# Weighing a pair's probability blocks in one run, moving half a query projection, and copying each unit's last turned block on ScalarE

## The chip, the cores and the metric

The kernel runs on 1 core of a Trainium2 chip. The metric is device time in microseconds (us), one launch, median of several runs. TensorE (PE in the profile, its weight loads PEld) multiplies; VectorE (DVE), ScalarE (ACT) and GpSimd (POOL) compute on data elsewhere; the engines run their own queues in order and meet only through semaphores.

## The reference, cut to what matters

One encoder layer over two sequences of 512 tokens, 1024 wide. The changed part is the windowed attention:

```
logits = einsum(q_blk, k_blk) * scale + bias        # 128 queries against up to 384 keys
m      = max(max(logits), sink)
p      = exp(logits - m)
denom  = sum(p) + exp(sink - m)
out    = einsum(p / denom, v_blk)                   # 8 query heads on 2 key heads
```

Ahead of it stand the input layer norm, the projections to queries, keys, values and a Fourier branch; behind it the output projection `w_o`, a residual and layer norm, a gated convolutional FFN (most of the time) and a last layer norm. All is float32; every large product is made of three matmuls on high and low parts (`mm3`, L792 to L794).

## The kernel before

The kernel is written straight on the engines: each engine has one program, written out by hand in its order, and waits on counting semaphores. Nothing else sets the order.

**Units and pairs.** Attention has 16 units (`unit(n)`, L63): a block of 128 queries of one sequence, for one of the two key heads, with its four query heads (j = 0 to 3). Two neighbouring units, 2e and 2e+1, share the query block and sequence: pair e, eight of them. A block sees two or three key blocks: units 0, 1, 4, 5 and 12 to 15 have two, the other eight have three.

**What a unit goes through.** PE makes the scores of each head (`scores`, L998 and L999, two matmuls into one of three PSUM banks; a bank is free again when DVE has read the scores three heads back). DVE adds the bias and takes the maximum (`logits`, L1510). ACT takes the exponential (`exp`, L2098). POOL divides all four heads by the denominator (`normalise`: a power at L710, four multiplications at L713, then a small write of the sink column for a later unit, L695). PE transposes the probabilities, one key block at a time, four heads to a block (`turn_probs`, L1021, into PSUM banks 3, 4 and 5). A copy takes each turned block to SBUF tile `pT`: DVE the first two (`probs_out`, L1518), ACT the third, where there is one (`probs_third`, a copy recorded at L1912). PE then multiplies with the values (`weigh_pair`, L1042). Each of these matmuls, two to a block and key head pair, leaves two rows in the trace, so that a key block of a pair shows as x4. ACT and DVE take the pair's result out of PSUM in a high and low part (`attn_high`: `mah` and the square `sqa`, L2113; `attn_low`: `mal`, L1298), and POOL adds squares up (`attn_squares`, L721 and L723).

**The unit loop.** Every engine has a loop over n = 0 to 15 that mixes stages of different units. PE, in unit n: scores of unit n+2 and transposes of unit n in turn, then at its end a part of the weighing. In an even unit n it weighs all but the last key block of pair n/2-1, in the odd unit after it the last key block. At its first transposes of unit n PE waits for POOL's division of unit n and for the copies of unit n-1 out of the same banks. DVE, in unit n: the four `logits` of unit n+2, in odd units from 5 on `attn_low`, in units 4, 5, 11 and 13 a low part of the weights `wol` (`wo_low`, L1529), and last the copies of unit n. ACT, in unit n: the `exp` of unit n+2, with the third block's copy behind the third of them; `attn_high` at the end of even units from 4 on; in unit 15 four high parts of weights (`wo_high`, L2119). POOL: `normalise` of unit n+2, `attn_squares` behind the odd ones from 7 on, and once, behind unit 2, a power over eight numbers (`rf`, L732).

**Around the loop.** The query, key and value projections are run as `project(j, h)` in halves h = 0 and 1; the last, `project(11, ...)`, has its first half ahead of the loop and its second at the start of unit 1, with its ACT part (`proj_high`) and DVE part (`proj_low`, L1354) in unit 1 as well. In front of the loop PE also sums squares of the Fourier branch (L977). From unit 14 on, PE runs the first tiles of the output projection (`out_four`) between units; behind unit 15 come `out_four(2)`, `out_attn(0)`, the attention's square sums (`attn_square_sums`, L1085, which need all of POOL's sums) and the rest.

Of the kernel before, what the change touches and what calls it, by code (L numbers as in the profile page):

```python
# [36 lines left out]
UNITS = NSEQ * TB * KV  # L37
# [22 lines left out]
PAIRS = ((0, 0), (1, 0), (0, 1), (1, 1), (2, 0), (2, 1), (3, 0), (3, 1))  # L60


def unit(n):  # L63

    return (*PAIRS[n // 2], n % 2)
# [9 lines left out]
def key_blocks(blk):  # L75
    return [kb for kb in (blk - 1, blk, blk + 1) if 0 <= kb < TB]


def pt_before(n):
    return sum(len(key_blocks(unit(v)[0])) for v in range(n))  # L80


def thirds_before(n):

    return sum(1 for v in range(n) if len(key_blocks(unit(v)[0])) == 3)


def qk_count(j):
# [86 lines left out]
def build(nc, x_prompt, x_sample, ln_in_g, ln_in_b, rel_table, w_in, attn_sink, w_fourier, g_attn,  # L175
# [171 lines left out]
    with ExitStack() as ctx:  # L347
        ps = ctx.enter_context(nc.psum_tensor("ps", [P, 8, 512], F32))

        def sem(name):  # L350
            return ctx.enter_context(nc.semaphore(name))
# [30 lines left out]
            "bf_done", "X_hi_done", "X_lo_done", "s1_ps", "f_hi", "f_lo", "s2_ps", "odd_out", "four_out", "mf_lo", "sq_done", "sqf_done", "ss_ps",  # L382
            "var_mix", "rstd_mix")]

        s_ps, logit_done, sink_set, ex_done, p_ready, pt_ps, pt_out, pt_third, pv_done, o_sq, o_lo, sqa_done = [
            sem(n) for n in ("s_ps", "logit_done", "sink_set", "ex_done", "p_ready", "pt_ps", "pt_out", "pt_third", "pv_done", "o_sq",
                             "o_lo", "sqa_done")]

        wo_hi, wo_lo, wf_ps, wa_ps, w_free, gb_ready, xn_ready, x0_ready, x1T_ps, y1_done, x1_lo = [sem(n) for n in (
# [399 lines left out]
        def _(pe):  # L789
# [181 lines left out]
            def four_square_sums():  # L971
                pe.wait_ge(sqf_done, 6)
                pe.wait_ge(four_out, 3 * 7)
                pe.wait_ge(const_set, 3)
                for t in range(TT):
                    q = t % TB * P
                    last = pe.matmul(ps[:, 6, t:t + 1], sqN[:, t // TB, q:q + P], ones[:], start=True, stop=True)  # L977
                last.then_inc(ss_ps, 1)
# [21 lines left out]

            def turned(n, i):

                if i < 2:
                    pe.wait_ge(pt_out, 2 * n + i + 1)
                else:
                    pe.wait_ge(pt_third, thirds_before(n + 1))

            def turn_probs(n, i):
                if i == 0:
                    pe.wait_ge(p_ready, 4 * n + 4)  # L1010
                    if n == 0:
                        pe.wait_ge(qk_lo, qk_count(10))
                        pe.wait_ge(four_out, 3 * 8)
                if i < 2 and n:
                    turned(n - 1, i)
                elif i == 2 and thirds_before(n):
                    pe.wait_ge(pt_third, thirds_before(n))
                if n == 2 and i == 2:
                    pe.wait_ge(qk_lo, 12)
                for j in range(GRP):  # L1020
                    last = pe.transpose(ps[:, 3 + i, j * P:(j + 1) * P], prob[:, n % 3, j, 1 + i * P:1 + (i + 1) * P], ident[:])  # L1021
                last.then_inc(pt_ps, 1)

            def weigh_pair(e, blocks):


                blk, b = PAIRS[e]
                kbs = key_blocks(blk)
                if e == 0:
                    pe.wait_ge(vz_out, 2)  # L1030
                    pe.wait_ge(var_mix, 1)
                elif e == 1:
                    pe.wait_ge(mf_lo, 8)
                    pe.wait_ge(sq_done, 8)
                elif blocks[0] == 0:
                    pe.wait_ge(o_sq, e - 1)
                    pe.wait_ge(o_lo, e - 1)
                for i in blocks:
                    turned(2 * e + 1, i)
                    for kv in range(KV):  # L1040
                        n, rows = 2 * e + kv, slice(kv * HD, (kv + 1) * HD)
                        last = pe.matmul(ps[rows, 6 + e % 2, :], vz[b][:, kbs[i], rows], pT[n % 4 // 2][:, n % 2, i, :],  # L1042
                                         start=i == 0, stop=i == len(kbs) - 1)
                if blocks[-1] == len(kbs) - 1:
                    last.then_inc(pv_done, 1)

            def out_four(g):
                t, h = GROUPS[g]
                b, tok = t // TB, slice(t % TB * P, (t % TB + 1) * P)
                if g == 0:  # L1050
                    pe.wait_ge(pt_third, thirds_before(12))
                elif g == 1:
                    pe.wait_ge(logit_done, 63)
                elif g == 2:
                    pe.wait_ge(logit_done, 64)
                else:
                    pe.wait_ge(w_free, max(g - 2, 2))
                for k in range(4):
                    pe.wait_ge(wo_lo, 8 * h + k + 1)
                    last = mm3(ps[:, four_bank(g), :], mfh[b][:, k, tok], mfl[b][:, k, tok], woh[2 * h][:, k, :], wol[2 * h][:, k, :],  # L1060
                               k == 0, k == 3)
                last.then_inc(wf_ps, 1)

            def out_attn(g):
                t, h = GROUPS[g]
                b, tok = t // TB, slice(t % TB * P, (t % TB + 1) * P)
                if g < 3:
                    pe.wait_ge(pt_out, 2 * UNITS)
                    pe.wait_ge(logit_done, 64)
                    pe.wait_ge(o_lo, PAIRS.index((t % TB, b)) + 1)  # L1070
                elif g == 3:
                    pe.wait_ge(o_lo, 8)
                for k in range(4):
                    pe.wait_ge(wo_lo, 8 * h + 4 + k + 1)
                    last = mm3(ps[:, attn_bank(g), :], mah[b][:, k, tok], mal[b][:, k, tok], woh[2 * h + 1][:, k, :], wol[2 * h + 1][:, k, :],
                               k == 0, k == 3)
                last.then_inc(wa_ps, 1)
# [43 lines left out]
            scores(1, 3)  # L1121
            project(11, 0)
            four_square_sums()

            for n in range(UNITS):
                if n == 1:
                    project(11, 1)
                if n >= UNITS - 2:
                    out_four(n - UNITS + 2)
                for j in range(GRP):  # L1130
                    if n + 2 < UNITS:
                        scores(n + 2, j)
                    if 1 <= j <= len(key_blocks(unit(n)[0])):
                        turn_probs(n, j - 1)
                if n >= 2:
                    blocks = range(len(key_blocks(PAIRS[n // 2 - 1][0])))
                    weigh_pair(n // 2 - 1, blocks[-1:] if n % 2 else blocks[:-1])
            weigh_pair(UNITS // 2 - 1, range(2))
            out_four(2)
            out_attn(0)  # L1140
            attn_square_sums()
# [152 lines left out]
        def _(dve):  # L1294
# [253 lines left out]
            for n in range(UNITS):  # L1548
                for j in range(GRP):
                    if n + 2 < UNITS and j < 2:  # L1550
                        logits(n + 2, j)
                    if n == 1 and j == 1:
                        proj_low(11)
                    if n + 2 < UNITS and j == 1:
                        logits(n + 2, 2)
                        logits(n + 2, 3)
                    if j == 1 and n >= 5 and n % 2:
                        attn_low((n - 5) // 2)
                    if j == 1 and n - 1 in WO_UNITS:
                        wo_low(0, WO_UNITS.index(n - 1))  # L1560
                    if 1 <= j <= 2:
                        probs_out(n, j - 1)
                if n == UNITS - 1:
                    for k in range(4):
                        wo_low(1, k)
                    attn_low(UNITS // 2 - 2)
# [342 lines left out]
        def _(act):  # L1909
# [188 lines left out]
                act.activation(prob[:, n % 3, j, 0:1 + width], prob[:, n % 3, j, 0:1 + width], ACT.Exp, bias=negm[:, n % 3, j:j + 1], scale=-1.0,  # L2098
                               accum_out=rowsum[:, n % 3, j:j + 1]).then_inc(ex_done, 1)

            def probs_third(n):
                act.wait_ge(pt_ps, pt_before(n) + 3)
                if n >= 4:
                    act.wait_ge(pv_done, (n - 4) // 2 + 1)
                copy(pT[n % 4 // 2][:, n % 2, 2, :], ps[:, 5, :], pt_third)

            def attn_high(e):
                blk, b = PAIRS[e]
# [19 lines left out]
            exp(1, 2)  # L2128
            exp(1, 3)
            for n in range(UNITS):  # L2130
                if n == 1:
                    proj_high(11)
                for j in range(GRP):
                    if n + 2 < UNITS:
                        exp(n + 2, j)
                    if j == 2 and len(key_blocks(unit(n)[0])) == 3:
                        probs_third(n)
                if n >= 4 and n % 2 == 0:
                    attn_high(n // 2 - 2)
                if n in WO_UNITS:  # L2140
                    wo_high(0, WO_UNITS.index(n))
                elif n == UNITS - 1:
                    for k in range(4):
                        wo_high(1, k)
                    attn_high(UNITS // 2 - 2)
# [246 lines left out]
```

## Time and profile before

| | us |
|---|---|
| median of 3 runs | 962.35 (962.32 to 962.85) |
| the profiled execution, its own time | 963.37 |
| its span, first to last instruction | 961.6 |
| PE busy | 944.0 (98%) |
| DVE busy | 786.2 (82%) |
| ACT busy | 471.7 (49%) |
| POOL busy | 282.2 (29%) |
| mean granted TensorE clock | 0.998 of full |

The first column of a row is the start, the second the length. The unit loop stands between 152.9 and 222 us of the span. A busy share of the whole span is a mean over very different stages; for the changed part the rows of those 70 us are to be read, above all where an engine starts late and what released it. PE rows overlap their neighbours, since matmuls are pipelined: the distance from one start to the next is what a matmul costs its engine.

### The profile page before, as it was taken

Reading aid. Unit: us, or ns where it says so; the run is one execution under the profiler, and the core shown is the slowest. Engines: PE = TensorE matmul, PEld = TensorE weight load, DVE = VectorE, ACT = ScalarE, POOL = GpSimd, SP = SyncE. Lnnn points to the kernel's source line nnn. Section 1 sums busy time; section 2 is a strip of 40 time slices with the busy share of each in tenths; the row PEclk is TensorE's granted clock in tenths of the full one; section 3 lists DMA queues with packets and bytes.
Section 4 is the critical chain, followed back from the end, with each engine's and each line's share of the span. In section 5 each row is a group of like instructions: output and inputs, shape, how many; then the busy total and the mean of one; then the engine's idle time right before and its main releaser. Section 6 shows DMA issues by size and latency. Waiting matters only on the chain.

```text
span 961.6 us, 12084 instructions
## 1 busy us (share of the span) xinstructions
PE 944.0 (98%) x4402; PEld 773.6 (80%) x4402; DVE 786.2 (82%) x1147; ACT 471.7 (49%) x706; POOL 282.2 (29%) x257
## 2 busy tenths in 40 slices
PE   7999999999999999999999999999999999999996
PEld 6888887667888788888888888888888888888885
DVE  5666488987886899889798888898888699977798
ACT  5575467868014664554455445445545754333200
POOL 2300327993940000010010001100000199990032
PEclk9999999999999999999999999999999999999999
DMA  8245153928031136365555464654527886564212
GB/s 312 83 87 175 22 132 136 304 45 305 10 144 43 67 91 160 79 164 132 121 142 134 100 172 100 142 148 105 153 66 262 339 340 232 190 229 171 96 66 109
DMA packets 110811, 142.06 MB, mean 148 GB/s; under 512 B 21164, under 2 KB 72320, under 8 KB 110753
## 3 DMA queue, kind: packets, MB, share of 16 engines
q1 hardware_dynamic: 104352, 129.69, 40.6%
q0 software_dynamic: 5184, 9.44, 7.2%
q10 hardware_dynamic: 1216, 2.17, 0.7%
q8 instruction: 35, 0.57, 0.2%
q14 instruction: 24, 0.19, 0.1%
HBM read 112.18 MB, written 47.97 MB: 167 GB/s over the span
## 4 chain that ended last, share of the span: by engine, by line
PE 93%; DVE 4%; issue 2%; DMA 1%; ACT 0%; POOL 0%; SPq 0%; DVEq 0%
PE ps L792 28%; PE ps L794 28%; PE ps L793 28%; PE ps L1042 2%; PE ps L1021 2%; DVE bn L1301 1%; DVE acc L1862 1%; PE ps L998 1%; PE ps L1154 1%; PE ps L999 1%; DMA acc<-in_x_prompt 1%; PE ps L827 1%; DVE pT L1518 0%; DVE prob L1510 0%; DVE mv L1305 0%
## 5 line engine op out<-in xcount | busy, mean ns | idle before, releaser
L792 PE MATMUL ps<-db_hi,ga_hi 128*128 128x512 f32 x252 | 98.0, 389 | 0.0
L793 PE MATMUL ps<-db_lo,ga_hi 128*128 128x512 f32 x252 | 98.0, 389 | 0.0
L794 PE MATMUL ps<-db_hi,ga_lo 128*128 128x512 f32 x252 | 98.0, 389 | 0.0
L792 PE MATMUL ps<-x1h,wa_hi 128*128 128x512 f32 x192 | 75.6, 394 | 0.0
L794 PE MATMUL ps<-x1h,w_lo 128*128 128x512 f32 x192 | 74.8, 389 | 0.0
L2220 ACT ACTIVATE hc<-U,taps 128x512 f32<-128x512 f32 x60 | 48.7, 813 | 53.1 <-DVE U L1697 41.5
L793 PE MATMUL ps<-x1l,wa_hi 128*128 128x512 f32 x192 | 74.7, 389 | 0.0
L737 POOL TENSOR_TENSOR acc<-acc,gain_bc 128x1024 f32<-128x1024 f32 x12 | 40.5, 3374 | 84.6 <-ACT bias_bc L1912 84.6
L2225 ACT ACTIVATE hc<-hc 128x512 f32<-128x512 f32 x44 | 27.9, 633 | 71.3 <-DVE hc L1714 71.3
L1912 ACT ACTIVATE ga_hi<-ga_raw 128x1536 fp32r<-128x1536 f32 x21 | 31.3, 1490 | 62.0 <-DMA db_raw<-in_w_down 28.8
L1298 DVE TENSOR_TENSOR ga_lo<-ga_raw,ga_hi 128x1536 fp32r<-128x1536 f32 x21 | 48.5, 2310 | 9.9 <-ACT ga_hi L1912 9.9
L793 PEld LDWEIGHTS ps<-db_lo,ga_hi 128*128 128x128 f32 x252 | 47.3, 188 | 9.9
L794 PEld LDWEIGHTS ps<-db_hi,ga_lo 128*128 128x128 f32 x252 | 47.3, 188 | 9.8
L792 PEld LDWEIGHTS ps<-db_hi,ga_hi 128*128 128x128 f32 x252 | 47.3, 188 | 9.8
L1298 DVE TENSOR_TENSOR w_lo<-w_raw,wa_hi 128x512 fp32r<-128x512 f32 (+1 forms) x64 | 54.9, 884 | 0.0
L1912 ACT ACTIVATE wa_hi<-w_raw 128x1024 fp32r<-128x1024 f32 x44 | 46.4, 1062 | 15.8 <-DVE w_raw L1615 15.4
L764 POOL DMA_DIRECT2D ts_scratch<-ts_scratch x9 | 7.3, 812 | 154.6 <-DVE gated L1724 154.6
L760 POOL DMA_DIRECT2D ts_scratch<-in_w_down x9 | 7.6, 842 | 143.8 <-DVE gated L1726 143.8
L1912 ACT ACTIVATE U<-ps 128x512 f32<-128x512 f32 x60 | 35.6, 594 | 25.2 <-PE ps L794 25.1
L1710 DVE SCALAR_TENSOR_TENSOR hc<-U,taps,hc 128x511 f32<-128x511 f32 x60 | 43.2, 748 | 5.5 <-ACT hc L2220 5.5
L1714 DVE SCALAR_TENSOR_TENSOR hc<-U,taps,hc 128x511 f32<-128x511 f32 x60 | 43.3, 749 | 1.4
L794 PEld LDWEIGHTS ps<-x1h,w_lo 128*128 128x128 f32 x192 | 36.0, 188 | 7.5
(314 smaller groups left out, 2892.5 us busy)
## 6 DMA issues: line engine op xcount, KB each, us to landing
w_raw<-in_w_up SPq DMA_DIRECT2D x44, 512.0 KB, 4.9
ga_raw<-gs_scratch SPq DMA_DIRECT2D x21, 768.0 KB, 4.6
ts_scratch<-in_w_down SPq DMA_DIRECT2D x12, 768.0 KB, 14.9
gs_scratch<-gsum SPq DMA_DIRECT2D x9, 1024.0 KB, 4.5
db_raw<-ts_scratch SPq DMA_DIRECT2D x12, 768.0 KB, 6.2
db_raw<-in_w_down SPq DMA_DIRECT2D x9, 768.0 KB, 6.5
ts_scratch<-in_w_down POOLq DMA_DIRECT2D x18, 256.0 KB, 5.1
gs_scratch<-gated SPq DMA_DIRECT2D x9, 512.0 KB
```

The costliest lines, as they stand in the source:

```text
L737: chain.mark(pool.tensor_tensor(dst, dst, gain_bc[:], ALU.mult))
L792: pe.matmul(out, whi, xhi, start=start, stop=False, skip_group_check=onto)
L793: pe.matmul(out, whi, xlo, start=False, stop=False, skip_group_check=onto)
L794: return pe.matmul(out, wlo, xhi, start=False, stop=stop, skip_group_check=onto)
L1021: last = pe.transpose(ps[:, 3 + i, j * P:(j + 1) * P], prob[:, n % 3, j, 1 + i * P:1 + (i + 1) * P], ident[:])
L1042: last = pe.matmul(ps[rows, 6 + e % 2, :], vz[b][:, kbs[i], rows], pT[n % 4 // 2][:, n % 2, i, :], start=i == 0, stop=i == len(kbs) - 1)
L1298: dve.tensor_tensor(out, full, f32(hi), ALU.subtract).then_inc(done, 1)
L1710: chain.mark(dve.scalar_tensor_tensor(out=hc[:, part, b, 1:SEQ], in0=src[:, 0:SEQ - 1], scalar=tap(v, part, 0), in1=hc[:, part, b, 1:SEQ], ...
L1714: dve.scalar_tensor_tensor(out=hc[:, part, b, 0:SEQ - 1], in0=src[:, 1:SEQ], scalar=tap(v, part, 1), in1=hc[:, part, b, 0:SEQ - 1], op0=AL ...
L1912: ins = act.activation(out, in_, ACT.Copy, scale=scale) if scale != 1.0 else act.activation(out, in_, ACT.Copy)
L2220: act.activation(hc[:, part, b, :], src, ACT.Identity, bias=taps[:, 1, col + 2 * FT:col + 2 * FT + 1], scale=taps[:, 0, col + 2 * FT:col + ...
L2225: act.activation(hc[:, 0, b, :], hc[:, 0, b, :], ACT.Gelu).then_inc(gelu_done, 1)
```

## The change

Three things are moved, and no arithmetic changes.

1. `weigh_pair(e)` takes all key blocks of a pair in one run, at the end of the even unit 2e+2. The part at the end of the odd unit is gone.
2. `project(11, 1)` stands ahead of the unit loop, its ACT and DVE parts in unit 0 (on DVE between the second and third `logits`).
3. ACT copies the last turned block of every unit (`probs_last`), not just third ones; DVE copies the others. So DVE has 24 such copies for 32, ACT 16 for 8. Waits on the copies are counted anew.

```
             def turned(n, i):
-                if i < 2:
-                    pe.wait_ge(pt_out, 2 * n + i + 1)
-                else:
-                    pe.wait_ge(pt_third, thirds_before(n + 1))
+                if i < len(key_blocks(unit(n)[0])) - 1:
+                    pe.wait_ge(pt_out, firsts_before(n) + i + 1)
+                else:
+                    pe.wait_ge(pt_last, n + 1)
...
-            def weigh_pair(e, blocks):
+            def weigh_pair(e):
...
-                elif blocks[0] == 0:
+                else:
                     pe.wait_ge(o_sq, e - 1)
                     pe.wait_ge(o_lo, e - 1)
-                for i in blocks:
+                for i in range(len(kbs)):
...
             four_square_sums()
+            project(11, 1)
 
             for n in range(UNITS):
-                if n == 1:
-                    project(11, 1)
...
-                if n >= 2:
-                    blocks = range(len(key_blocks(PAIRS[n // 2 - 1][0])))
-                    weigh_pair(n // 2 - 1, blocks[-1:] if n % 2 else blocks[:-1])
-            weigh_pair(UNITS // 2 - 1, range(2))
+                if n >= 2 and n % 2 == 0:
+                    weigh_pair(n // 2 - 1)
+            weigh_pair(UNITS // 2 - 1)
...
-                    if n == 1 and j == 1:
+                    if n == 0 and j == 1:
                         proj_low(11)
...
-                    if 1 <= j <= 2:
+                    if 1 <= j < len(key_blocks(unit(n)[0])):
                         probs_out(n, j - 1)
...
-            def probs_third(n):
-                act.wait_ge(pt_ps, pt_before(n) + 3)
+            def probs_last(n):
+                i = len(key_blocks(unit(n)[0])) - 1
+                act.wait_ge(pt_ps, pt_before(n + 1))
                 if n >= 4:
                     act.wait_ge(pv_done, (n - 4) // 2 + 1)
-                copy(pT[n % 4 // 2][:, n % 2, 2, :], ps[:, 5, :], pt_third)
+                copy(pT[n % 4 // 2][:, n % 2, i, :], ps[:, 3 + i, :], pt_last)
...
-                if n == 1:
+                if n == 0:
                     proj_high(11)
                 for j in range(GRP):
                     if n + 2 < UNITS:
                         exp(n + 2, j)
-                    if j == 2 and len(key_blocks(unit(n)[0])) == 3:
-                        probs_third(n)
+                    if j == 2:
+                        probs_last(n)
```

How the instructions stand. PE, the end of the even unit 6 and the start of unit 7, before (the rows with `pT` are the weighing, those with `ident` the transposes):

```order
L1021 MATMUL ps<-ident,prob 128x128 x4
L1042 MATMUL ps<-pT_137,vz_132 64x512 x4
L998 MATMUL ps<-kh_130,q_129 128x384
L999 MATMUL ps<-kl_131,q_129 128x384
L998 MATMUL ps<-kh_130,q_129 128x384
```

and now:

```order
L1020 MATMUL ps<-ident,prob 128x128 x4
L1041 MATMUL ps<-pT_137,vz_132 64x512 x6
L998 MATMUL ps<-kh_130,q_129 128x384
L999 MATMUL ps<-kl_131,q_129 128x384
L998 MATMUL ps<-kh_130,q_129 128x384
```

The last key block has come into the even unit. PE, the end of the odd unit 7 up to the first transposes of unit 8, before:

```order
L998 MATMUL ps<-kh_130,q_129 128x384
L999 MATMUL ps<-kl_131,q_129 128x384
L1021 MATMUL ps<-ident,prob 128x128 x4
L1042 MATMUL ps<-pT_137,vz_132 64x512 x2
L998 MATMUL ps<-kh_125,q_123 128x256
L999 MATMUL ps<-kl_126,q_123 128x256
L998 MATMUL ps<-kh_125,q_123 128x256
```

and now:

```order
L998 MATMUL ps<-kh_130,q_129 128x384
L999 MATMUL ps<-kl_131,q_129 128x384
L1020 MATMUL ps<-ident,prob 128x128 x4
L998 MATMUL ps<-kh_125,q_123 128x256
L999 MATMUL ps<-kl_126,q_123 128x256
L998 MATMUL ps<-kh_125,q_123 128x256
L999 MATMUL ps<-kl_126,q_123 128x256
L1020 MATMUL ps<-ident,prob 128x128 x4
```

Nothing but four score matmuls stands between the last transposes of unit 7 and the first of unit 8. DVE in unit 0, before (`prob,negm` are the logits, the pT row the two copies of the unit):

```order
L1510 ISA prob,negm<-ps,bias_134,nsink_66 128x384
L1510 ISA negm 128x1
L1510 ISA prob,negm<-ps,bias_134,nsink_66 128x384
L1510 ISA negm 128x1
L1510 ISA prob,negm<-ps,bias_134,nsink_66 128x384
L1510 ISA negm 128x1
L1510 ISA prob,negm<-ps,bias_134,nsink_66 128x384
L1510 ISA negm 128x1
L1518 TENSOR_SCALAR pT_136<-ps 128x512 x2
```

and now:

```order
L1507 ISA prob,negm<-ps,bias_134,nsink_66 128x384
L1507 ISA negm 128x1
L1507 ISA prob,negm<-ps,bias_134,nsink_66 128x384
L1507 ISA negm 128x1
L1351 SCALAR_TENSOR_TENSOR q_128<-ps,q_128 64x512
L1351 SCALAR_TENSOR_TENSOR q_129<-ps,q_129 64x512
L1507 ISA prob,negm<-ps,bias_134,nsink_66 128x384
L1507 ISA negm 128x1
L1507 ISA prob,negm<-ps,bias_134,nsink_66 128x384
L1507 ISA negm 128x1
L1515 TENSOR_SCALAR pT_136<-ps 128x512
```

The low part of the projection stands between the logits of one unit, and one copy is gone. ACT in units 0 and 1, before:

```order
L1912 ACTIVATE q_128<-ps 64x512
L1912 ACTIVATE q_129<-ps 64x512
L2098 ACTIVATE prob,rowsum<-prob,negm 128x385 x4
L2098 ACTIVATE prob,rowsum<-prob,negm 128x257 x3
L1912 ACTIVATE pT_137<-ps 128x512
```

and now:

```order
L1909 ACTIVATE q_128<-ps 64x512
L1909 ACTIVATE q_129<-ps 64x512
L2095 ACTIVATE prob,rowsum<-prob,negm 128x385 x3
L1909 ACTIVATE pT_136<-ps 128x512
L2095 ACTIVATE prob,rowsum<-prob,negm 128x385 x4
L1909 ACTIVATE pT_136<-ps 128x512
```

A copy now stands ahead of the last exponential of each unit with two key blocks too. POOL's and SyncE's orders are unchanged.

## Rows read from the trace of the kernel before

**Rows 1.** Busy time by stage: stretch, us, PE, PEld, DVE, ACT, POOL, clock, DMA.

```profile
222.00:330.00 108.00, 107.97 (x510) 88.13 (x511) 80.76 (x117) 44.27 (x58) 43.60 (x25) 1.00 0.31 107
```

**Rows 2.** Timeline of PE, unit 7: start, us, instruction, count, [idle before <-releaser].

```profile
184.40 0.42 PE L998 MATMUL ps<-kh,q 128*128 128x384 f32 x1
...
185.36 1.08 PE L1042 MATMUL ps<-pT,vz 128*64 128x512 f32 x4
186.37 0.44 PE L998 MATMUL ps<-kh,q 128*128 128x384 f32 x1
...
187.17 0.60 PE L1021 MATMUL ps<-ident,prob 128*128 128x128 f32 x4
```

**Rows 3.** Timeline of DVE: the copies of units 5 and 7.

```profile
178.47 1.28 DVE L1518 TENSOR_SCALAR pT<-ps 128x512 f32<-128x512 f32 x2
...
186.18 1.28 DVE L1518 TENSOR_SCALAR pT<-ps 128x512 f32<-128x512 f32 x2
```

**Rows 4.** Timeline of PE: last scores in units 5 and 11, next first transposes.

```profile
176.03 0.42 PE L998 MATMUL ps<-kh,q 128*128 128x384 f32 x1
...
179.30 0.63 PE L1021 MATMUL ps<-ident,prob 128*128 128x128 f32 x4 [0.76 <-DVE pT L1518]
...
201.09 0.36 PE L998 MATMUL ps<-kh,q 128*128 128x256 f32 x1
...
204.18 0.63 PE L1021 MATMUL ps<-ident,prob 128*128 128x128 f32 x4 [0.49 <-DVE pT L1518]
```

**Rows 5.** Timeline of PE: start of the loop, and first transposes of unit 4.

```profile
152.90 0.43 PE L998 MATMUL ps<-kh,q 128*128 128x384 f32 x1
...
155.28 0.40 PE L792 MATMUL ps<-xh,st_hi 128*128 128x512 f32 x1
...
158.01 0.33 PE L998 MATMUL ps<-kh,q 128*128 128x384 f32 x1
...
170.53 0.60 PE L1021 MATMUL ps<-ident,prob 128*128 128x128 f32 x4
```

**Rows 6.** Timelines of DVE and ACT: last logits and exponential of unit 2, a copy.

```profile
155.48 0.62 DVE L1510 CUSTOM_DVE_ANT_0 prob<-ps,bias,nsink 128x384 f32<-128x384 f32 x1 [0.16 <-PE ps L999]
...
159.86 1.39 DVE L1354 SCALAR_TENSOR_TENSOR q<-ps,q 64x512 fp32r<-64x512 f32 x2
...
156.14 0.62 ACT L2098 ACTIVATE prob<-prob,negm 128x385 f32<-128x385 f32 x1
...
182.13 0.58 ACT L1912 ACTIVATE pT<-ps 128x512 f32<-128x512 f32 x1
```

**Rows 7.** Timeline of POOL: units 2 to 4.

```profile
156.96 1.01 POOL L710 TENSOR_TENSOR rden<-rowsum,one_neg 128x4 f32<-128x4 f32 x1
...
160.48 1.65 POOL L732 TENSOR_TENSOR rf<-vf,half_neg 128x8 f32<-128x8 f32 x1
163.33 1.01 POOL L710 TENSOR_TENSOR rden<-rowsum,one_neg 128x4 f32<-128x4 f32 x1 [1.20 <-ACT prob L2098]
...
167.98 1.85 POOL L713 TENSOR_SCALAR prob<-prob,rden 128x256 f32<-128x256 f32 x4
```

**Rows 8.** Timelines of PE, DVE and ACT: behind the transposes of unit 15.

```profile
218.24 1.04 PE L1021 MATMUL ps<-ident,prob 128*128 128x128 f32 x8
219.20 2.79 PE L1042 MATMUL ps<-pT,vz 128*64 128x512 f32 x12
...
218.87 1.29 DVE L1518 TENSOR_SCALAR pT<-ps 128x512 f32<-128x512 f32 x2 [1.58 <-PE ps L1021]
...
217.69 2.56 ACT L2119 ACTIVATE woh0A<-wor0A,vec 128x512 fp32r<-128x512 f32 x4 [1.12 <-DMA wor0A<-in_w_o]
```

**Rows 9.** Timelines of POOL and DVE: two sums of squares, and `wol` beside one.

```profile
216.64 0.75 POOL L721 TENSOR_TENSOR sqa<-sqa 128x256 f32<-128x256 f32 x1 [0.71 <-ACT sqa L2113]
...
221.49 1.25 POOL L721 TENSOR_TENSOR sqa<-sqa 128x256 f32<-128x256 f32 x1 [3.56 <-ACT sqa L2113]
...
220.08 3.22 DVE L1529 SCALAR_TENSOR_TENSOR wol0A<-wor0A,vec,woh0A 128x512 fp32r<-128x512 f32 x4
```

More of the change, by code:

```diff
@@ L80, in pt_before, with firsts_before @@
     return sum(len(key_blocks(unit(v)[0])) for v in range(n))
-def thirds_before(n):
-    return sum(1 for v in range(n) if len(key_blocks(unit(v)[0])) == 3)
+def firsts_before(n):
+    return pt_before(n) - n
 def qk_count(j):
@@ L383, in build @@
             "var_mix", "rstd_mix")]
-        s_ps, logit_done, sink_set, ex_done, p_ready, pt_ps, pt_out, pt_third, pv_done, o_sq, o_lo, sqa_done = [
-            sem(n) for n in ("s_ps", "logit_done", "sink_set", "ex_done", "p_ready", "pt_ps", "pt_out", "pt_third", "pv_done", "o_sq",
+        s_ps, logit_done, sink_set, ex_done, p_ready, pt_ps, pt_out, pt_last, pv_done, o_sq, o_lo, sqa_done = [
+            sem(n) for n in ("s_ps", "logit_done", "sink_set", "ex_done", "p_ready", "pt_ps", "pt_out", "pt_last", "pv_done", "o_sq",
                              "o_lo", "sqa_done")]
@@ L1013, in turn_probs @@
                         pe.wait_ge(four_out, 3 * 8)
[L1014 to L1017, printed above, removed]
+                before = [v for v in range(n) if i < len(key_blocks(unit(v)[0]))]
+                if before:
+                    turned(before[-1], i)
                 if n == 2 and i == 2:
@@ L1043, in weigh_pair @@
                                          start=i == 0, stop=i == len(kbs) - 1)
-                if blocks[-1] == len(kbs) - 1:
-                    last.then_inc(pv_done, 1)
+                last.then_inc(pv_done, 1)
             def out_four(g):
@@ L1050, in out_four @@
                 if g == 0:
-                    pe.wait_ge(pt_third, thirds_before(12))
+                    pe.wait_ge(pt_last, 12)
                 elif g == 1:
@@ L1067, in out_attn @@
                 if g < 3:
-                    pe.wait_ge(pt_out, 2 * UNITS)
+                    pe.wait_ge(pt_out, firsts_before(UNITS))
+                    pe.wait_ge(pt_last, UNITS)
                     pe.wait_ge(logit_done, 64)
```

## The prediction, made before the changed kernel was run

> **What bounds the kernel now.** I read the page first: PE, the busiest engine by far, is hardly ever idle over the span. Then busy time by stage: behind the unit loop PE is busy 107.97 of 108 us [rows 1], and no row there, nor up to the last stage, shows PE waiting. So whatever PE gains or loses in the loop reaches the end one for one, and the question is how long PE takes from 152.9 to 222 us. Last I went through the timelines of the loop, engine by engine, since there PE is released by others, and looked at what a wait of PE follows. Three of its first transposes start late behind a DVE copy; two of them are in rows 4, 0.76 and 0.49 us.
>
> The reader is to see one interval, from the last scores of an odd unit n to the first transposes of unit n+1. In unit 7 it is 187.17 - 184.40 = 2.77 us [rows 2]. On DVE these scores start a chain: last logits, `mal`, the first copy, which begins at 186.18 [rows 3]. In unit 5 PE starts 179.30 - 178.47 = 0.83 us behind the begin of its copy [rows 3, 4]. So in unit 7 the chain was done at 186.18 + 0.83 = 187.01, a chain of 2.61 us, and PE came 0.16 us after it. In units 5 and 11, where `wol` stands in the chain too, it is 3.27 and 3.09 us, and PE waited for it [rows 4]. The chain and PE are thus level, and what keeps PE busy while the chain runs is the odd unit's weighing: 186.37 - 185.36 = 1.01 us [rows 2].
>
> **Part 1, the weighing in one run.** A row of it costs (2.79 - 1.08) / 8 = 0.214 us [rows 2, 8], a key block (x4) 0.86, so a run has 0.15 us of its own. Six runs go, which is 0.9 us of PE. But the moved block no longer lies beside the DVE chain. None of the copies that went to ACT is in that chain: it ends with the first copy of the odd unit, which stays on DVE. So the interval keeps its length while the even unit ahead of it grows by 0.86 us:
> - units 4 and 5: 3.27 us stays, +0.86.
> - units 6 and 7: 2.77 becomes 2.61, +0.86 - 0.16 = +0.70.
> - units 8 and 9: the same order as in 6 and 7, with a little less PE work in the interval; I take a value between the others, +0.8.
> - units 10 and 11: 3.09 us stays, +0.86.
> - units 12 and 13: behind unit 13 stands `out_four(0)`, which covers the chain: +0.86 - 1.01 = -0.15.
> - unit 14 takes a block more, +0.86. At the end pair 7 used to start 0.96 us behind the transposes of unit 15 with pair 6's last block as cover, and was done at 0.96 + 12 x 0.214 + 0.15 = 3.68. Now it needs the copy: DVE starts 218.87 - 218.24 = 0.63 us after them, takes 0.65, PE follows 0.18 later, 1.46 in all, and 8 x 0.214 + 0.15 = 1.86 more is 3.32 [rows 8]. Together +0.86 - 0.36 = +0.50.
>
> Waits added: none of new kind. `pv_done` comes a unit earlier for pairs 0 to 6, so ACT's and DVE's waits on it ease.
>
> **Part 2, the projection half.** It costs PE 158.01 - 155.28 = 2.73 us in either place [rows 5]. In front of the loop it delays the scores of unit 2 by that much, and with them the whole circle scores, logits, exponential, division. On DVE its low part now stands between these logits, 1.39 us; on ACT the copy of unit 0 stands ahead of the last exponential, 0.58; DVE had 0.16 us of idle time to give [rows 6]. So the last exponential of unit 2 is late by 2.73 + 1.39 + 0.58 - 0.16 = 4.54 us, and POOL starts its division at 156.96 + 4.5 = 161.5. POOL then has, without a pause, that division and `rf`, 160.48 + 1.65 - 156.96 = 5.17 us, and the divisions of units 3 and 4, 167.98 + 1.85 - 163.33 = 6.50 us [rows 7]: done at 173.13. PE's first transposes of unit 4 wait for it, at 173.2 against 170.53 [rows 5], **+2.7**. PE's own work up to there is 0.15 us less, and DVE's 1.2 us less, so neither comes later than POOL. From below: DVE used to stand idle while PE ran the half inside the loop, and the new order fills that hole, so that with a POOL that kept up the term would be 0. From above, each of the three divisions might lose what a POOL instruction loses in rows 9, 0.5 us: 4.2.
>
> **Part 3, the copies.** Eight copies of 0.65 us leave DVE and cost ACT 0.58 each [rows 6, 8]. On DVE they stood behind the copy that PE waits for, so this gives PE nothing by itself. On ACT each delays the last exponential of a unit by up to 0.58. In the middle of the loop a pair of units becomes 0.7 to 0.86 us longer for PE and not for POOL, which gives more than the 0.58 back, so I take 0; the bound is four units (4, 5, 12, 13) of 0.58, 2.3. At the end it makes ACT late: `wo_high` for four weights, 2.56 us, stood before the transposes' end and now waits for them and the copy. Counted from the start of unit 15's transposes, ACT is done with these at 1.7 + 2.56 = 4.3, with pair 6's two reads (0.58 each, an estimate by the copy) at 5.4, POOL's sums of squares (0.75, and about 0.5 for the second, half as wide) at 6.7, ACT's second square at 7.3, POOL at 8.6. PE comes for the square sums at 3.32 + 24 matmuls of 2.73 / 12, 8.8. So nothing waits, by 0.2 us. If the sums take 1.25 instead of 0.75 and the short ones grow alike, PE waits 1.5 us [rows 9]. I take 0, because the slow one ran beside DVE's `wol` instructions (220.08 to 223.30) and the fast one did not, and now the four `wol` behind the four `wo_high` are over at 4.3 + 0.8 = 5.1.
>
> The Trainium skill, page "SBUF — State Buffer", section "Who interferes with whom", says that a DVE instruction with two SBUF inputs contends with a GpSimd instruction that reads SBUF, and one with at most one does not. `wol` has two (`wor`, `woh`), and rows 9 agree. By that rule the term is 0; without it, were POOL slow at the loop's end for another reason, it would be +1.5.
>
> **The sum.** 2.7 + 0.86 + 0.70 + 0.8 + 0.86 - 0.15 + 0.50 = 6.27 us. The profiled execution took 963.37 us with a span of 961.6; its like would take 969.6. The median of the runs is 1.0 lower, 962.35, and the forecast is 962.35 + 6.27 = **968.6**.
>
> **The rivals.**
> - *Faster: PE is the bound and the chains are short enough.* Place: the interval behind odd units. PE alone would need 2.77 - 1.01 = 1.76 us there. If DVE's chain, freed of copies ahead of it, took under 1.76 us, PE would save the 0.9 us of run starts and lose its old waits, 0.76 + 0.49: -2.15, 960.2. Against it: the chain in unit 7 is 2.61 us of DVE work and two hand-overs, with none of the removed copies in it.
> - *The start costs nothing.* POOL catches up, or PE's later waits swallow its delay; only part 1 acts: 6.27 - 2.7 = 3.6, 965.9. For it: POOL stood idle 1.2 us before unit 3 [rows 7]. Against it: that pause lies behind `rf`, and the new delay is larger.
> - *Within 0.2%.* The start costs 2.7, but the intervals behind odd units are shortened by DVE having its other work done earlier, so that they grow PE by nothing and the 2.15 us of the rival above come off: +0.55, 962.9. The same argument stands against it.
> - *More.* ACT's copies reach POOL and PE (2.3) or the square sums are late (1.5): 970.1 to 972.4.
>
> **How the numbers follow.** Chances: forecast 0.74, with its own range from 966.9 to 970.2 (the start between 1 and 3.5, the square sums up to 0.8); start free 0.10; within 0.2% 0.06; faster 0.04; more 0.06. The range should leave out 0.2: it starts at 965.5, which takes in the rival without the start, and ends at 970.5. 0.2% is 1.9 us, about what a measurement of this kernel can tell from no change. The faster case lands at 960.2, just beyond it, so faster gets 0.03, same 0.08 and slower 0.89.
>
> **What would show it.** After: PE rows of the weighing in 8 runs (x8 or x12). PE idle ahead of the first transposes of units 6, 8, 10 and 12, released by DVE's pT copy, of some 1.8 (0.76 and the 1.01 that went), 0.85 (2.61 less 2.77 - 1.01), 1 and 1.5 (0.49 + 1.01) us. POOL's division of unit 2 near 161.5 and PE idle ahead of the first transposes of units 2 and 3 behind POOL; unit 4's near 173.2. 24 copies on DVE, 16 on ACT. `out_four(2)` at about 219.20 + 2.73 + 6.3 = 228.2 [rows 8], and the rest of the span shifted alike. The prediction is wrong if PE shows no idle time there, if the copies ahead of units 6 to 12 start less than 1.8 us behind the last scores, if later stages give the shift back, or if the granted clock falls below 1.00 in the loop.

## The result

| | median, us | ratio to before | 95% interval |
|---|---|---|---|
| before | 963.0 (962.32 to 964.48, 6 runs) | | |
| changed | 969.38 (968.28 to 970.76, 6 runs) | 1.0065 | 1.0052 to 1.0078 |

The changed kernel is slower by 6.3 us (0.65%, interval 5.0 to 7.5). The forecast was 968.6, 6.27 over the runs then known; the range 965.5 to 970.5 holds the result. The profiled execution took 969.54 us, span 967.7 against 961.6.

First the page of the changed kernel: busy us, share and instructions (as rows of before, the table above).

```profile
PE 943.4 (97%) x4402; PEld 775.0 (80%) x4402; DVE 782.9 (81%) x1139; ACT 475.2 (49%) x714; POOL 277.7 (29%) x257
```

PE does the same work (944.0 before), DVE has eight instructions fewer and ACT eight more. The time is in waits. The waits from 150 to 238 us, first one row of the kernel before, then the changed kernel: who waited for whom, us in total, times, longest.

```profile
PE ps L1021 <- DVE pT L1518: 2.0, 3, 0.8
```

```profile
PE ps L1020 <- DVE pT L1515: 6.2, 5, 2.0
...
PE ps L1020 <- POOL prob L713: 2.0, 1, 2.0
...
PEld ps L1084 <- POOL sqA L723: 0.2, 1, 0.2
```

PE's transposes wait 6.2 us for DVE's copies, in five places, where it was 2.0 us in three, and once for POOL. That the 6.2 is close to the 6.3 us of the result is chance. The last row is a weight load, which lies beside running matmuls. All waits in PE's rows of the loop come to 9.6 us, for 3.0 before. Here they stand in PE's timeline (start, us, instruction, count, [idle before <-releaser]); it answers to [rows 2, 4, 5, 8].

```profile
150.67 1.84 PE L977 MATMUL ps<-ones,sqN 128*128 128x1 f32 x16
...
159.08 0.44 PE L998 MATMUL ps<-kh,q 128*128 128x384 f32 x1 [1.06 <-DVE negm L1507]
...
160.31 0.63 PE L1020 MATMUL ps<-ident,prob 128*128 128x128 f32 x4 [0.61 <-DVE pT L1515]
...
164.51 0.85 PE L1020 MATMUL ps<-ident,prob 128*128 128x128 f32 x4 [1.95 <-POOL prob L713]
...
170.47 0.60 PE L1020 MATMUL ps<-ident,prob 128*128 128x128 f32 x4
...
173.27 0.63 PE L1020 MATMUL ps<-ident,prob 128*128 128x128 f32 x4
...
174.98 2.80 PE L1041 MATMUL ps<-pT,vz 128*64 128x512 f32 x12
...
182.92 0.63 PE L1020 MATMUL ps<-ident,prob 128*128 128x128 f32 x4 [1.96 <-DVE pT L1515]
...
191.50 0.63 PE L1020 MATMUL ps<-ident,prob 128*128 128x128 f32 x4 [0.87 <-DVE pT L1515]
...
200.92 0.63 PE L1020 MATMUL ps<-ident,prob 128*128 128x128 f32 x4 [1.10 <-DVE pT L1515]
...
210.21 0.63 PE L1020 MATMUL ps<-ident,prob 128*128 128x128 f32 x4 [1.63 <-DVE pT L1515]
...
219.14 1.04 PE L1020 MATMUL ps<-ident,prob 128*128 128x128 f32 x8
...
224.83 1.04 PE L1020 MATMUL ps<-ident,prob 128*128 128x128 f32 x8
226.31 1.94 PE L1041 MATMUL ps<-pT,vz 128*64 128x512 f32 x8 [0.44 <-DVE pT L1515]
228.17 0.50 PE L792 MATMUL ps<-woh0F,mfh 128*128 128x512 f32 x1
```

The reader is to see four first transposes of even units (6, 8, 10, 12) that each start behind a wait for a DVE copy. Before, two of these four waited, 0.76 and 0.49 us [rows 4], and the odd unit's weighing stood in each interval. In the chain on DVE that ends at 182.92, the copy stands where it stood before, behind `mal` and `wol`:

```profile
180.29 0.62 DVE L1507 CUSTOM_DVE_ANT_0 prob<-ps,bias,nsink 128x384 f32<-128x384 f32 x1
...
180.83 0.69 DVE L1295 TENSOR_TENSOR mal<-ps,mah 128x512 fp32r<-128x512 f32 x1
181.43 0.74 DVE L1526 SCALAR_TENSOR_TENSOR wol0F<-wor0F,vec,woh0F 128x512 fp32r<-128x512 f32 x1
182.09 0.69 DVE L1515 TENSOR_SCALAR pT<-ps 128x512 f32<-128x512 f32 x1
```

From the copy's start to PE's it is 182.92 - 182.09 = 0.83 us, as in [rows 3, 4]. Behind the loop nothing is given back. Busy time by stage (stretch, us, PE, PEld, DVE, ACT, POOL, clock, DMA, GB/s):

```profile
228.20:336.00 107.80, 107.80 (x511) 87.98 (x510) 81.03 (x118) 45.13 (x62) 43.24 (x25) 1.00 0.32 109
```

### The profile page after: what moved, and what is told of

Same layout as the page of the kernel before. It is cut to its first block, busy times and chain, and to the rows that moved or that the text cites. A ratio compares the mean times of both kernels' runs of the same rounds, so it can differ in the third digit from the quotient of the medians.

```text
span 967.7 us, 12082 instructions
## 1 busy us (share of the span) xinstructions
PE 943.4 (97%) x4402; PEld 775.0 (80%) x4402; DVE 782.9 (81%) x1139; ACT 475.2 (49%) x714; POOL 277.7 (29%) x257
## 4 chain that ended last, share of the span: by engine, by line
PE 92%; DVE 4%; issue 2%; ACT 1%; POOL 0%; DMA 0%; DVEq 0%; SPq 0%; ACTq 0%; POOLq 0%
PE ps L792 28%; PE ps L794 28%; PE ps L793 28%; PE ps L1041 2%; PE ps L1020 2%; DVE bn L1298 1%; DVE acc L1859 1%; PE ps L998 1%; PE ps L1151 1%; PE ps L999 1%; PE ps L827 1%; DVE pT L1515 0%; DMA acc<-in_x_prompt 0%; PE ps L802 0%; PE ps L815 0%
## 5 line engine op out<-in xcount | busy, mean ns | idle before, releaser
L1507 DVE CUSTOM_DVE_ANT_0 prob<-ps,bias,nsink 128x256 f32<-128x256 f32 (+1 forms) x64 | 32.5, 549 | 17.1 <-PE ps L999 16.4
```

Source lines behind the costliest of these rows:

```text
L1507: dve.tensor_tensor_reduce(prob[:, n % 3, j, 1:1 + width], ps[:, (GRP * n + j) % 3, 0:width], bias8[:, h, first:first + width], -1.0, nsin ...
```

## The experiments

The theory, called the cover theory below: PE waits at an even unit's first transposes for a DVE chain; the odd unit's weighing used to fill that time, and it was moved away; the moved projection adds a late start of its own; the copies matter little. The rivals are named with each run. All kernels ran beside the kernel before, in two groups in which it took 962.68 and 962.77 us (25 and 15 runs). Differences below are the ratio's, in us, and their intervals reach about 1 us to either side.

Each kept trace also gives the loop's length, from the square sums ahead of it to `out_four(2)`. It is free of where the loop happens to begin, but it is one execution each. In the kernel before it is 221.93 - 151.20 = 70.73 us, of which 170.53 - 151.20 = 19.33 us go up to unit 4's first transposes; in the changed kernel 228.17 - 150.67 = 77.50 us, 6.77 more.

```profile
151.20 1.84 PE L977 MATMUL ps<-ones,sqN 128*128 128x1 f32 x16
...
221.93 0.50 PE L792 MATMUL ps<-woh0F,mfh 128*128 128x512 f32 x1
```

**The weighing alone.** The kernel before with part 1 only:

```
-                    weigh_pair(n // 2 - 1, blocks[-1:] if n % 2 else blocks[:-1])
+                if n >= 2 and n % 2 == 0:
+                    weigh_pair(n // 2 - 1)
```

> The kernel before with the weighing alone in one run (part 1); projection and copies as before. Cover theory: the intervals from the last scores of units 5, 7, 9 and 11 to the next first transposes last 3.3, 2.6, 2.6 and 3.1 us, held by DVE's copy, while each even unit has 0.86 us more: +3.2 us there; the start gives 0.6 back (the run of unit 3 goes, and there the chain is short), the end costs +0.5: +3.0 us, ratio 1.003. Rival (the moved start and the ACT copies make the time, the weighing in one run saves run starts): -0.9 to 0 us.

965.91 us, ratio 1.0031 (1.0020 to 1.0043): +3.0. PE's timeline shows the waits of the changed kernel in a kernel that has nothing else of it:

```profile
179.12 0.63 PE L1021 MATMUL ps<-ident,prob 128*128 128x128 f32 x4 [1.97 <-DVE pT L1516]
...
187.69 0.63 PE L1021 MATMUL ps<-ident,prob 128*128 128x128 f32 x4 [0.87 <-DVE pT L1516]
...
197.11 0.63 PE L1021 MATMUL ps<-ident,prob 128*128 128x128 f32 x4 [1.10 <-DVE pT L1516]
...
206.39 0.63 PE L1021 MATMUL ps<-ident,prob 128*128 128x128 f32 x4 [1.63 <-DVE pT L1516]
```

They are the same to 0.01 us. The loop is 74.03 us long in this trace, 3.30 more than before. From unit 4 to unit 12 it grows by 3.27, as foretold (3.2), while the start gives back 0.2 and not 0.6. The rival, a gain of run starts, is out.

**The projection half alone.** Part 2 only:

```
+            project(11, 1)
             for n in range(UNITS):
-                if n == 1:
-                    project(11, 1)
...
-                    if n == 1 and j == 1:
+                    if n == 0 and j == 1:
                         proj_low(11)
```

> The kernel before with the projection half alone moved in front of the loop (part 2). Cover theory: no interval behind an odd unit changes; POOL's division of unit 2 starts near 160.9 instead of 156.96 and unit 4's first transposes come near 172.6 instead of 170.5: +2.1 us, kept to the end, ratio 1.002. Rival (the start is taken back by waits that follow): 0 to +0.5 us. Rival (TensorE's clock falls during the waits): more than +2.1, with a granted clock below 1.00 in the stretch from 160 to 170.

964.85 us, ratio 1.0018 (1.0010 to 1.0027): +1.7. POOL releases PE twice, at units 2 and 3, and the granted clock is 1.00 all through the loop:

```profile
162.80 0.66 PE L1021 MATMUL ps<-ident,prob 128*128 128x128 f32 x4 [0.96 <-POOL prob L713]
...
167.91 0.65 PE L1021 MATMUL ps<-ident,prob 128*128 128x128 f32 x4 [1.44 <-POOL prob L713]
```

So the half in front costs by POOL's late divisions, and with the loop's later intervals as before (0.76 us of wait ahead of unit 6) nothing takes it back. In the trace it costs more than foretold: unit 4's first transposes stand 22.09 us behind the square sums, +2.76 for +2.1. POOL's release at unit 3 is that late, and PE's own work up to unit 4, 171.67 - 167.91 = 3.76 us, as long as before, follows it; the expectation had POOL pace PE up to unit 4. The timed +1.7 (1.0 to 2.6) is below the trace's 2.76; the last section has a possible reason.

**The copies alone.** Part 3 only, the changed kernel with parts 1 and 2 undone:

```
-                    if j == 2 and len(key_blocks(unit(n)[0])) == 3:
-                        probs_third(n)
+                    if j == 2:
+                        probs_last(n)
```

> The kernel before with the copies alone changed (part 3): each unit's last turned block is copied by ScalarE. Cover theory: none of the moved copies is in the chain that PE waits for, so 0 us within 0.3; the waits of 0.8 and 0.5 us ahead of units 6 and 12 stay. Rival (ACT's copies delay the exponentials and by them POOL and PE): +1 to +2.3 us. Rival (DVE is the tight engine and is freed): -1 us.

963.36 us, ratio 1.0004 (0.9995 to 1.0013): +0.4, not told from none. PE's waits of 0.76 and 0.46 us ahead of units 6 and 12 stay, so DVE is not relieved where PE waits for it. The loss of 1 us or more is at the edge of the interval, the gain of 1 us is out. But the first rival's path is there, in small: ACT's copy of unit 1 stands ahead of the last exponential of unit 3, POOL divides unit 3 later, and PE waits for it at unit 3's first transposes, where it did not before:

```profile
166.08 0.66 PE L1020 MATMUL ps<-ident,prob 128*128 128x128 f32 x4 [0.52 <-POOL prob L713]
```

The loop is 71.34 us long, 0.61 more, and all of it arises ahead of unit 4. The two-block units later in the loop (4, 5, 12 and 13) add nothing.

**Without the projection half.** The changed kernel with part 2 undone.

> The changed kernel with the projection half back in unit 1 (parts 1 and 3 stay). Cover theory: the part 1 sum alone, +3.0 us against the kernel before, and granted clock 1.00 through the start. Rival (parts 1 and 3 need the moved start to cost anything): 0 us.

966.61 us, ratio 1.0038 (1.0025 to 1.0050): +3.7, with the 3.0 of the theory inside the interval. The granted clock was not 1.00: it fell to 0.74 from 160 to 164 us and 0.67 up to 166, so that half of the expectation was wrong (see the last section). The three parts measured alone give 3.0 + 1.7 + 0.4 = 5.1 of 6.3 us, with intervals of about 1 us each. By the loop's length in their traces, in none of which the clock fell in the loop, they give 3.30 + 2.76 + 0.61 = 6.67 of 6.77 us.

**POOL's power moved away.** The changed kernel with

```
-                if s == 0:
-                    pool.wait_ge(var_mix, 1)
-                    pool.tensor_tensor(rf[:], vf[:], half_neg[:], ALU.pow).then_inc(rstd_mix, 1)
+            pool.wait_ge(var_mix, 1)
+            pool.tensor_tensor(rf[:], vf[:], half_neg[:], ALU.pow).then_inc(rstd_mix, 1)
             pool.wait_ge(var_mix, 2)
```

> The changed kernel with POOL's power over eight numbers (rf, 1.65 us) moved from behind unit 2's division to behind the loop. As the prediction had it (POOL paces PE without a pause up to unit 4): unit 4's first transposes come 1.65 us earlier, -1.6 us against the changed kernel. As the trace of the changed kernel reads (POOL holds PE only at unit 2; then the slow clock and DVE's chain do): 0 us within 0.3.

967.53 us, ratio 1.0047 (1.0034 to 1.0059): +4.5, which is 1.7 less than the changed kernel (1.0065, from its own runs beside the kernel before). So the 0 us that I read from the changed trace is wrong, and the prediction's -1.6 fits. The traces say why it is not all `rf`. Counted from unit 0's first transposes, unit 4's start after 171.20 - 155.44 = 15.76 us here, after 173.27 - 155.93 = 17.34 in the changed kernel, and after 171.73 - 154.91 = 16.82 in the kernel with the filled wait below, whose clock did not fall. About 0.5 us is then the clock of that one execution and 1.06 is `rf`: with POOL 1.65 us earlier, the next to release PE is DVE's copy (it starts at 170.37, 0.83 us ahead). The clock may be in the timed 1.7 too: the mean granted clock of a whole execution was 0.998 in three of these five runs, and at most 0.996 in all six of the changed kernel.

```profile
171.20 0.63 PE L1019 MATMUL ps<-ident,prob 128*128 128x128 f32 x4
```

**The chain shortened.** In the changed kernel, `mal` of units 5, 7, 9 and 11 goes into the next even unit, between the second and third logits, and `wol` of units 5 and 11 behind the copies of units 6 and 12:

```
+                    if j == 1 and 6 <= n <= 12 and n % 2 == 0:
+                        attn_low((n - 6) // 2)
                     if n + 2 < UNITS and j == 1:
                         logits(n + 2, 2)
                         logits(n + 2, 3)
-                    if j == 1 and n >= 5 and n % 2:
+                    if j == 1 and n >= 13 and n % 2:
                         attn_low((n - 5) // 2)
-                    if j == 1 and n - 1 in WO_UNITS:
-                        wo_low(0, WO_UNITS.index(n - 1))
+                    if j == 1 and n in (4, 13):
+                        wo_low(0, (4, 6, 12, 13).index(n))
...
+                if n in (6, 12):
+                    wo_low(0, (4, 6, 12, 13).index(n))
```

> The changed kernel, with mal taken out of the DVE chain in units 5, 7, 9 and 11 (it stands in the next even unit between the second and third logits) and wol of units 5 and 11 behind the copies of units 6 and 12. Cover theory: the chain is 2.0 us in all four, PE's idle time ahead of units 6, 8, 10 and 12 falls from 2.0, 0.9, 1.1 and 1.6 us to 0.2 to 0.6 each: -3.6 us against the changed kernel. Rival (PE waits there for ACT's or POOL's part, and the DVE copy only happens to end last): 0 to -1 us.

966.32 us, ratio 1.0033 (1.0021 to 1.0046): +3.2, 3.1 less than the changed kernel (1.0065). The four waits were 1.96, 0.87, 1.10 and 1.63; now they read

```profile
180.01 0.63 PE L1020 MATMUL ps<-ident,prob 128*128 128x128 f32 x4 [0.70 <-DVE pT L1515]
...
189.16 0.66 PE L1020 MATMUL ps<-ident,prob 128*128 128x128 f32 x4 [1.46 <-POOL prob L713]
...
198.03 0.63 PE L1020 MATMUL ps<-ident,prob 128*128 128x128 f32 x4 [0.51 <-DVE pT L1515]
...
206.30 0.66 PE L1020 MATMUL ps<-ident,prob 128*128 128x128 f32 x4 [0.58 <-POOL prob L713]
```

The DVE chain was the cause, and with it shorter POOL's division is the next wait, in two of the four; at unit 8 PE waits longer than before, 1.46 us for 0.87, so there the rival is right. The four waits fall from 5.56 to 3.25 us, by 2.3 and not by the 3.6 foretold. The timed 3.1 is more than the traces have, within the intervals: the loop is 75.04 us long, 2.46 less than in the changed kernel, 0.56 of that ahead of unit 4. There the clock fell in this execution as well, but at no cost (see the last section).

**The chain shortened in the kernel before.** The same edit there:

> The kernel before with the same shorter chain. Cover theory: with the odd units' weighing as cover the chain of 2.0 us is hidden whole, and the old waits ahead of units 6 and 12, 0.76 and 0.49 us, go: -1.3 us against the kernel before, the fastest of all. Rival (PE's next wait, for POOL's division, takes their place): 0 us.

961.97 us, ratio 0.9988 (0.9979 to 0.9997): -1.2, the fastest of all and faster than the kernel before. Its trace has no wait for a copy ahead of units 6 to 12, and one of 0.18 us for POOL. From unit 4 to `out_four(2)` it takes 50.60 us for 51.40, 0.8 less where 1.3 was foretold; ahead of unit 4 its clock fell.

```profile
177.96 0.60 PE L1021 MATMUL ps<-ident,prob 128*128 128x128 f32 x4
...
186.42 0.66 PE L1021 MATMUL ps<-ident,prob 128*128 128x128 f32 x4 [0.18 <-POOL prob L713]
```

**PE's wait filled.** The changed kernel with 20 transposes into an unused bank ahead of the wait of 1.95 us:

```
+                    if n == 2:
+                        for _ in range(20):
+                            pe.transpose(ps[:, 7, 0:P], ident[:], ident[:])
                     pe.wait_ge(p_ready, 4 * n + 4)
```

> The changed kernel with 20 transposes of the identity into an unused bank ahead of PE's wait for unit 2's probabilities (1.8 us of work that nothing reads, in 2.0 us of idle time). Idle theory (PE's clock fell to half from 164.5 to 168 us because PE stood idle just before): the clock stays at 1.00, unit 2's transposes take 0.35 us and not 0.7, unit 4's first transposes come 0.5 us earlier, -0.5 us against the changed kernel. Rival (the fall has another cause): clock 0.5 there again, 0 us.

969.41 us, ratio 1.0067 (1.0054 to 1.0079): no difference to the changed kernel in the runs (1.0065). In the trace the clock stays at 1.00 and unit 4's first transposes come 0.52 us earlier (16.82 for 17.34 us after unit 0's), released by POOL:

```profile
171.73 0.66 PE L1023 MATMUL ps<-ident,prob 128*128 128x128 f32 x4 [0.39 <-POOL prob L713]
```

The runs don't show the half microsecond. The execution whose trace was kept, with a mean granted clock of 0.997, was also the shortest, 968.20 us; the other four had 0.995 or 0.996 and took 969.3 to 970.8. So the filling need not have kept the clock up in them. Nor does it prove that idle time makes the clock fall: in the kernel with `rf` moved away PE waits 1.05, 0.61 and 1.94 us in the same places as in the changed kernel (1.06, 0.61 and 1.95), and its clock stayed at 1.00. The cause of the fall stays open.

## Why the prediction was right, step by step

The time from one even unit's first transposes to the next, before [rows 2, 4, 5, 8] and after, follows the prediction's sum term by term:

| piece | before | after | difference | predicted |
|---|---|---|---|---|
| up to unit 4 | 170.53 | 173.27 | +2.74 | +2.7 |
| unit 4 to 6 | 8.77 | 9.65 | +0.88 | +0.86 |
| unit 6 to 8 | 7.87 | 8.58 | +0.71 | +0.70 |
| unit 8 to 12 | 17.01 | 18.71 | +1.70 | +0.8 + 0.86 |
| unit 12 to 15 | 14.06 | 14.62 | +0.56 | -0.15 + 0.86 |
| unit 15 to `out_four(2)` | 3.69 | 3.34 | -0.35 | -0.36 |
| sum | | | +6.24 | +6.27 |

The terms of the middle are within 0.05 us of the forecast and the one from unit 12 to 15 is 0.15 less. That the sum agrees to 0.03 us is luck: counted from the square sums it is +6.77, since the loop of the changed kernel began 0.53 us earlier, and in the kernel with the filled wait, whose clock did not fall, it is 77.08 - 70.73 = +6.35.

- **The interval behind an odd unit** is held by DVE's chain and keeps its length: in unit 5 from the last scores at 179.66 to 182.92, 3.26 us, for 3.27. The waits foretold were 1.8, 0.85, 1 and 1.5; they are 1.96, 0.87, 1.10 and 1.63. Three runs bear on it: the weighing alone makes the same waits, and the chain shortened takes time away in either kernel.
- **The late start.** POOL's division of unit 2 was foretold near 161.5; the loop of this execution began 0.53 us earlier (the square sums ahead of it at 150.67 for 151.20), and it stands at 161.07. The columns of POOL are those of [rows 7].

```profile
161.07 1.02 POOL L710 TENSOR_TENSOR rden<-rowsum,one_neg 128x4 f32<-128x4 f32 x1 [4.63 <-ACT prob L2095]
...
164.58 1.65 POOL L732 TENSOR_TENSOR rf<-vf,half_neg 128x8 f32<-128x8 f32 x1
166.19 1.00 POOL L710 TENSOR_TENSOR rden<-rowsum,one_neg 128x4 f32<-128x4 f32 x1
...
170.80 1.84 POOL L713 TENSOR_SCALAR prob<-prob,rden 128x256 f32<-128x256 f32 x4
```

- **One step was wrong in this execution.** The prediction had PE released at unit 4 by POOL, since "neither comes later than POOL", PE's own work or DVE's. POOL was done at 172.64 there; PE came at 173.27, at a DVE copy (172.44 + 0.83). The clock of PE had fallen in unit 2, unit 3 began at 170.47 without waiting for POOL, and DVE's chain from it ended last. That is 0.5 us over the term, and the earlier begin of the loop, which has nothing to do with the change, hides it. In the execution with the filled wait POOL does release unit 4, 171.73 - 149.65 = 22.08 us behind the square sums, which is +2.75 for the +2.7 of the term. I had named a granted clock below 1.00 in the loop as a sign that the prediction is wrong. That sign came. It took 0.5 us in this trace, and how much of the timed 6.3 us it is stays open (see the last section). The two paths by which the prediction adds up its time, DVE's chain and POOL's late divisions, are each seen in a run of its own.
- **The end.** The copy ahead of pair 7 makes PE wait 0.44 us, and the run ends 3.34 us behind unit 15's transposes for a foretold 3.32. The square sums do not wait, by a margin of 0.16 us for a foretold 0.2: POOL's last sum is done at 232.80 + 0.83 = 233.63, PE's begin at 233.79, and PE had work up to then.

```profile
229.99 0.74 POOL L721 TENSOR_TENSOR sqa<-sqa 128x256 f32<-128x256 f32 x1 [5.59 <-ACT sqa L2111]
230.81 0.47 POOL L723 TENSOR_TENSOR sqA<-sqa 128x128 f32<-128x128 f32 x1
231.98 0.74 POOL L721 TENSOR_TENSOR sqa<-sqa 128x256 f32<-128x256 f32 x1 [0.71 <-ACT sqa L2111]
232.80 0.83 POOL L723 TENSOR_TENSOR sqA<-sqa 128x128 f32<-128x128 f32 x1
```

  The first sum took 0.74 us with no `wol` beside it, for 1.25 before [rows 9], and the one short sum that took 0.83 for 0.47 ran while DVE's four `wol` did (from 232.55). The Trainium skill's page "SBUF — State Buffer", section "Who interferes with whom", says that a DVE instruction with two SBUF inputs contends with a GpSimd instruction that reads SBUF. The trace agrees with the numbers above.
- **The copies on ACT** were put at 0 in the middle, which the trace of the copies alone bears out. Alone they measure +0.4, with 0 inside the interval, and the 0.61 us of their trace lie at the start, where the prediction has the copy of unit 0 in its 4.54 us. The parts overlap there: alone they change the time up to unit 4 by -0.20, +2.76 and +0.61 us, together by +2.75 with the filled wait and +3.27 with the fallen clock.

## What to carry to other kernels

Before joining two pieces of work on the busiest engine, ask what each piece lies beside: here the joined run saves 0.15 us of run start each time and uncovers a chain on another engine, for which the waits grew by 0.87 to 1.2 us each. Compare the length of the chain from the last thing an engine hands out to the first thing it needs back with the work that it has in between; work taken out of that interval costs nearly its whole length (0.7 to 0.88 us for a block of 0.86), and work taken out of the other engine's chain gains only until the next waits are level. Relieving an engine helps where its instruction stands ahead of the awaited one, not behind it.

## What the hardware showed that was not expected

The granted clock of TensorE fell from 2.4 to 1.2 GHz for some 3 us near the loop's start, in four of the ten traces: the changed kernel, the one without the projection half, and both with the shorter chain. In the changed kernel (stretch, us, PE, PEld, DVE, ACT, POOL, clock, DMA, GB/s):

```profile
158.00:161.00 3.00, 1.32 (x9) 1.01 (x9) 2.97 (x9) 1.91 (x6) 0.00 (x0) 1.00 1.06 411
161.00:164.50 3.50, 1.56 (x12) 1.31 (x10) 2.90 (x11) 3.50 (x12) 3.33 (x6) 1.00 1.02 377
164.50:166.00 1.50, 1.49 (x8) 1.49 (x9) 0.17 (x1) 0.38 (x2) 1.50 (x2) 0.61 1.06 345
166.00:167.00 1.00, 1.00 (x7) 1.00 (x6) 0.32 (x2) 0.60 (x2) 1.00 (x2) 0.50 1.07 350
```

PE had been idle for more than half of the 6.5 us before. The kernel before with the short chain shows the same fall behind waits of 0.85, 0.16 and 0.73 us, which the kernel before has too (0.85, 0.15 and 0.73), at 1.00 throughout:

```profile
160.00:164.00 4.00, 3.17 (x17) 3.00 (x18) 3.26 (x13) 2.90 (x10) 2.69 (x5) 0.72 1.03 397
```

It thus comes in some executions and not in others with the same waits. What it costs differs with what holds PE next. With the changed kernel and the short chain it fell from 159 to 163 us, and unit 4's first transposes stand 22.04 us behind the square sums, for 22.08 with the filled wait and no fall: POOL releases them, and nothing is lost. In the changed kernel unit 2's transposes lost 1.0 us (2.36 us between the first and third for 1.35 with the filled wait), and 0.5 was left at unit 4. In the kernel before with the short chain, whose program is that of the kernel before up to there, unit 4 came after 170.11 - 149.33 = 20.78 us for 19.33: 1.45 us.

The untraced executions point the same way. The kernel before had a mean granted clock of 0.997 or 0.998 in 24 of its 40 runs, 962.4 us in the mean, and of 0.996 in 16, 963.8 us. The changed kernel was at 0.996 or 0.994 in all six. So some of its 6.3 us may be a clock that falls more often, about 0.8 us (an estimate: 24 of 40 times 1.4). At 0.997 or more the projection half alone is 2.5 us above the kernel before of the same group, near its trace's 2.76. This grouping was made after the fact, and where the clock fell in an untraced execution is not known; no experiment separates it.
